# Start-up loads, rotation and weight loads of a four-layer transformer kernel moved between engines and places

**Trace summary.** The page is one execution under the profiler, slowest core; times in us unless marked ns, Lnnn a source line. Parts: engine busy times, 40 slices in busy tenths (PEclk is TensorE's granted clock), DMA queues, the critical chain, the costliest instruction groups (busy, mean ns, idle before and its releaser), DMA issues.

```text
span 1944.6 us, 35914 instructions
## 1 busy us (share of the span) xinstructions
PE 1881.8 (97%) x15282; PEld 1776.9 (91%) x15282; DVE 1208.5 (62%) x1929; ACT 1028.7 (53%) x1832; POOL 53.0 (3%) x53
## 2 busy tenths in 40 slices
PE   5999999999999999999999999999999999899999
PEld 5879999999879999999999789999999987799999
DVE  4566776557566776556676467765456664667643
ACT  4454665445454665446645656554446456556542
POOL 0010000000010000000000000000000000000000
PEclk9999999999999999999999999999999999999999
DMA  7513455455513455453432223454444321344543
GB/s 263 220 67 131 174 200 178 192 205 189 219 66 131 175 213 183 188 207 141 150 109 91 84 109 130 162 186 172 175 172 141 122 96 67 122 152 174 188 181 131
DMA packets 46079, 304.02 MB, mean 156 GB/s; under 512 B 6368, under 2 KB 9184, under 8 KB 9696
## 3 DMA queue, kind: packets, MB, share of 16 engines
q1 hardware_dynamic: 41792, 290.59, 40.9%
q10 hardware_dynamic: 4128, 11.14, 1.5%
HBM read 300.10 MB, written 1.05 MB: 155 GB/s over the span
## 4 chain that ended last, share of the span: by engine, by line
PE 77%; DVE 10%; ACT 6%; issue 4%; DMA 1%; ACTq 1%; DVEq 0%
PE ps L965 66%; DVE units_lo L1889 4%; PE ps L1372 2%; ACT units_hi L1488 2%; ACT e L1633 1%; PE ps L1341 1%; DMA raw_units<-in_stream 1%; PE ps L1241 1%; PE ps L1247 1%; DVE small L2087 1%; PE ps L1288 1%; PE ps L1313 1%; DVE sums L1900 1%; ACT gate L1856 1%; ACT e L1784 0%
## 5 line engine op out<-in xcount | busy, mean ns | idle before, releaser
L1889 DVE TENSOR_TENSOR units_lo<-raw_units,units_hi 128x1024 fp32r<-128x1024 f32 (+2 forms) x548 | 661.5, 1220 | 116.9 <-ACT units_hi L1488 115.7
L1488 ACT ACTIVATE units_hi<-raw_units 128x1024 fp32r<-128x1024 f32 (+2 forms) x548 | 557.8, 1039 | 168.4 <-PE ps L965 152.7
L965 PE MATMUL ps<-h_hi,units_hi 128*128 128x256 f32 (+1 forms) x2512 | 395.5, 290 | 25.8 <-ACT units_hi L1488 20.7
L965 PE MATMUL ps<-h_hi,units_lo 128*128 128x256 f32 (+1 forms) x2512 | 377.5, 283 | 4.7 <-DVE units_lo L1889 4.7
L965 PE MATMUL ps<-h_lo,units_hi 128*128 128x256 f32 (+1 forms) x2512 | 375.7, 283 | 1.1 <-POOL h_lo L2374 1.1
L965 PEld LDWEIGHTS ps<-h_hi,units_hi 128*128 128x128 f32 x2512 | 334.7, 188 | 43.6 <-ACT units_hi L1488 21.6
L965 PEld LDWEIGHTS ps<-h_hi,units_lo 128*128 128x128 f32 x2512 | 332.5, 188 | 7.9 <-DVE units_lo L1889 7.4
L965 PEld LDWEIGHTS ps<-h_lo,units_hi 128*128 128x128 f32 x2512 | 332.1, 188 | 1.7 <-POOL h_lo L2374 1.5
L965 PE MATMUL ps<-ff_hi,units_hi 128*128 128x256 f32 (+1 forms) x1024 | 141.0, 280 | 0.0
L965 PE MATMUL ps<-ff_lo,units_hi 128*128 128x256 f32 (+1 forms) x1024 | 140.9, 280 | 0.0
L965 PE MATMUL ps<-ff_hi,units_lo 128*128 128x256 f32 (+1 forms) x1024 | 140.9, 280 | 0.0
(11 more groups left out here) (381 smaller groups left out, 2263.6 us busy)
## 6 DMA issues: line engine op xcount, KB each, us to landing
raw_units<-in_stream SPq DMA_DIRECT2D x274, 1024.0 KB, 4.8
w_k<-in_w ACTq DMA_DIRECT2D x4, 1024.0 KB, 7.2
w_v<-in_w ACTq DMA_DIRECT2D x4, 1024.0 KB, 16.0
consts<-in_consts SPq DMA_DIRECT2D x1, 1136.0 KB, 14.1
x_res<-in_x SPq DMA_DIRECT2D x1, 1024.0 KB, 6.1
out_x<-x_res SPq DMA_DIRECT2D x8, 128.0 KB, 5.2
consts<-in_consts ACTq DMA_DIRECT2D x1, 928.0 KB, 7.9
merge<-merge ACTq DMA_DIRECT2D x8, 68.2 KB, 2.1
```

The source lines that it names most:

```text
L965: i = matmul(out, stationary, moving, start=start and at == 0, stop=stop and at == len(passes) - 1, skip_group_check=True)
L1488: i = activation(m.hi[:, slot, cols], m.raw[:, u % NRAW, cols], ACT.Copy)
L1889: i = tt(m.lo[:, slot, cols], m.raw[:, u % NRAW, cols], m.hi[:, slot, cols].bitcast(F32), ALU.subtract)
```

**Old kernel.**

- median of 3 runs: 1947.37 us (1944.93 to 1949.41)
- the profiled execution: 1945.92 us, span 1944.6 us
- PE (TensorE matmul) busy: 1881.8 us, 97%
- DVE (VectorE) busy: 1208.5 us, 62%
- ACT (ScalarE) busy: 1028.7 us, 53%
- DMA: 304.02 MB, mean 156 GB/s
- x, issue to landing: 1024.0 KB, 6.1 us, issued at 0.72 us
- first 20 us: DMA share 0.89, 317 GB/s; PE 0.00 us busy
- 45 to 50 us (first layer): DMA share 1.00, 421 GB/s
- 480 to 490 us (second layer): DMA share 1.01, 421 GB/s

**Task.**

```python
def first_block(x, p, ...):          # x: 1 x 256 x 1024, DEPTH = 2
    for i in range(DEPTH):
        h = rmsnorm(x, norm_mix[i])
        z = h @ w_in[i]
        (q_a, kc, vc, ks_, vs_, kw, vw, g_nsa, rq, rk, rv, rg, merge_a, merge_b) = split_cols(z, IN_SPLITS)
        y_a = nsa_mixer(...) @ w_up_nsa[i]       # compresses kc and vc with cmp_w1_k, cmp_w1_v (2048 x 256 each)
        y_b = retention(rq, rk, rv, rg) @ w_up_ret[i]
        mix = jax.nn.sigmoid(merge_a) * y_a + jax.nn.sigmoid(merge_b) * y_b
        x = x + mix @ w_out[i]
        h = rmsnorm(x, norm_mlp[i])
        x = x + jnp.square(jax.nn.relu(h @ w_ff1[i])) @ w_ff2[i]
        gate = jax.nn.sigmoid(rmsnorm(x, norm_ple[i]) @ w_ple_gate[i])
        x = x + gate * (p[i] @ w_ple[i])
    return x

def retention(q_in, k_in, v_in, g_in):           # 4 heads of 128, chunks of the sequence
    q = rope(q_in.reshape(B, S, H, dk), pos)     # halves of 64: x1*cos - x2*sin, x1*sin + x2*cos
    k = rope(k_in.reshape(B, S, H, dk), pos) * (dk ** -0.5)
    ...
```

**Change tried.** Five things are done. (1) ScalarE issues only the start gains and the constants common to both kinds of layer; the meta tokens, the parameters and p go to SyncE's queue behind the third unit, p and the first kind's constants behind the fifth; x comes in two halves. (2) At the start ScalarE scales the eight chunks of x, splits unit 0, takes three squares, splits unit 1, and takes the other five; TensorE waits for each half of a unit by itself. (3) The meta tokens' preparation moves from ahead of the first product into the first layer, between two loads of compressions' weights. (4) The retention's rotation matmul of TensorE is gone; VectorE multiplies the two halves of the partitions, swapped, by the sine (its lower half now has the sign), in two instructions on 64 partitions each in place of one on 128. (5) In the second layer the four loads of the compressions' weights are spread over the end of the first layer; in the first layer two loads stand ahead of the q23 product and two behind it.

```diff
--- before.py
+++ after.py
@@ -73,7 +73,6 @@
                 r[base + a, base + half + a] = 1.0
         return r
 
-    c["rot_ret"] = rotation(128, 64, 0)
     c["rot_diff"] = rotation(128, 32, 0)
     c["rot_mla"] = rotation(96, 16, 64)
     f32 = np.float32
@@ -81,7 +80,7 @@
     inv = f32(10000.0) ** (-np.arange(64, dtype=f32) / f32(64))
     ang = (np.arange(SEQ, dtype=f32)[:, None] * inv[None, :]).astype(f32)
     c["cos_ret"] = np.tile(np.cos(ang).T, (2, 1))
-    c["sin_ret"] = np.tile(np.sin(ang).T, (2, 1))
+    c["sin_ret"] = np.concatenate([np.sin(ang).T, -np.sin(ang).T])
 
     pos = np.arange(TOK2, dtype=f32)
 
@@ -127,7 +126,7 @@
 
 
 BOTH = ("ident", "ones", "blk64", "causal_neg", "eps", "eps64", "eps96")
-FIRST = ("rot_ret", "cos_ret", "sin_ret", "decay", "cmp_neg", "cmp_01", "stack")
+FIRST = ("cos_ret", "sin_ret", "decay", "cmp_neg", "cmp_01", "stack")
 
 
 def const_places(tables):
@@ -209,6 +208,7 @@
 
         self.x_in, self.gains_in, self.both_in, self.first_in, self.second_in = map(
             new, ("x_in", "gains_in", "both_in", "first_in", "second_in"))
+        self.meta_in, self.x_up_in = new("meta_in"), new("x_up_in")
         self.params_in, self.p_in, self.stored = new("params_in"), new("p_in"), new("stored")
         self.w1_in = [new(f"w1_in_{n}") for n in range(4)]
         self.swapped = [new(f"swapped_{n}") for n in range(2)]
@@ -582,17 +582,21 @@
         def normed(key, unit, name, first, **how):
             self.project((key, layer), unit, act, "normed", [(name, first + c, 1.0) for c in range(2)], stage=stage, **how)
 
-        for n in range(4):
-            self.w1_to_come.append(("w1_load", layer, n // 2, n % 2))
+        if layer == 0:
+            self.w1_to_come = self.compressions(layer)
         self.opening([Product(("kv", layer, c), u0, act, "rows", c=c, arg=c, stage=stage) for c in range(2)],
                      [Product(("q01", layer, c), u0 + 1, act, "normed", c=c, arg=("zq", c, 1.0), stage=stage) for c in range(2)])
-        self.load_w1()
+        if layer == 0:
+            self.load_w1()
+            self.put("start_meta")
+            self.load_w1()
         normed("q23", u0 + 2, "zq", 2)
         self.put("z_sum", layer, 0)
-        self.load_w1()
+        if layer == 0:
+            self.load_w1()
+            self.load_w1()
         normed("k", u0 + 3, "zk", 0)
         self.put("z_sum", layer, 1)
-        self.load_w1()
         self.retention_ready = False
         self.filler = self.nsa(layer)
         self.project_tokens(("v", layer), u0 + 4, act, "tokens", [("vtok", n, 0, 128) for n in range(2)], stage=stage)
@@ -635,25 +639,34 @@
         self.mlp(layer, u0 + 30, ("ple", layer))
         u = u0 + 62
         self.flush()
+        if layer < DEPTH - 1:
+            self.w1_to_come = self.compressions(layer + 1)
         for k in range(KC):
             p = Product(("ple", layer, k), u, ("p", layer, None), "ple", c=k, kcs=2, arg=k, by="vs"[k % 2])
             self.product(p, {0: (0,), 4: (1,)}.get(k, ()), ends=k == KC - 1,
                          of_mixers={0: SB_, 1: SB_ + 1, 2: TB_ + 1, 3: YB_, 7: SB_}.get(k))
+        self.load_w1()
         self.pending = stage = ("ple", layer)
         gates = [[Product(("ple_gate", layer, 2 * n + c), u + 1 + n, ("h2", layer, stage), "gated", c=c, arg=2 * n + c, stage=stage)
                   for c in range(2)] for n in range(4)]
         self.opening(*gates[:2], deferred="gate_end")
         for n in range(2, 4):
+            self.load_w1()
             self.flush()
             for c, p in enumerate(gates[n]):
                 halves = {0: (0, 1)} if n == 3 else {0: (0,), 1: (1,)}
                 self.product(p, halves.get(c, ()), [("gate_end", p)], ends=c == 1)
+        self.load_w1()
         self.flush()
         self.put("tables")
 
+    def compressions(self, layer):
+
+        return [("w1_load", layer, kv, half) for kv in range(2) for half in range(2)]
+
     def load_w1(self):
 
-        for _ in range(2 if len(self.w1_to_come) == 2 else 1):
+        if self.w1_to_come:
             self.put(*self.w1_to_come.pop(0))
 
     def nsa(self, layer):
@@ -850,14 +863,14 @@
 
     def program(self):
         for k in range(KC):
-            self.chunk(("in", 0), k)
-            self.flush()
-        for _ in range(AHEAD):
+            self.put("first_chunk", k)
+        squares = (range(3), range(3, KC))
+        for unit in range(AHEAD):
             self.split(0)
-            self.flush()
             self.split(1)
             self.flush()
-        self.put("start_meta")
+            for k in squares[unit]:
+                self.put("first_square", k)
         for layer in range(DEPTH):
             self.first_layer(layer)
         for layer in range(DEPTH, LAYERS):
@@ -926,11 +939,11 @@
             for signal, event in free[b]:
                 yield from pe.wait_ge(signal, event)
 
-    def wait_weights(u, low):
+    def wait_weights(u, low, half=1):
         if low:
-            yield from pe.wait_ge(s.lo_made, (u, 1))
+            yield from pe.wait_ge(s.lo_made, (u, half))
         else:
-            yield from pe.wait_ge(s.hi_made, (u, 1))
+            yield from pe.wait_ge(s.hi_made, (u, half))
 
     def wait_act(act, k, low):
         name, layer, of = act
@@ -960,7 +973,7 @@
         passes = [(part, k) for ks in split for part in range(3) for k in ks]
         for at, (part, k) in enumerate(passes):
             stationary, moving, chunk = sides(k, int(part == 1), int(part == 2))
-            yield from wait_weights(u, part == 1)
+            yield from wait_weights(u, part == 1, 1 if chunks is None else 2 * k // n)
             yield from wait_act(p.act, chunk, part == 2)
             i = matmul(out, stationary, moving, start=start and at == 0, stop=stop and at == len(passes) - 1,
                        skip_group_check=True)
@@ -1166,16 +1179,6 @@
         i.then_inc(*s.applied(("nsa", layer, n)))
         if kind == "keys" and br == 1 and pair == t:
             free[YB_] = [(s.copied_s, ("yn", layer, t))]
-
-    def rope(layer, which, pair):
-        r, name = ((m.rq, "rq"), (m.rk, "rk"))[which]
-        yield from pe.wait_ge(s.first_in, "consts")
-        for c in range(2):
-            yield from pe.wait_ge(s.evac_v, (f"{name}{pair}", layer, c))
-        yield from wait_free(TB_)
-        v = r[:, 2 * pair:2 * pair + 2, :].rearrange("p a t -> p (a t)")
-        matmul(ps[:, TB_, :], m.const("rot_ret"), v, start=True, stop=True).then_inc(*s.rotated(("ret", layer, which, pair)))
-        free[TB_] = [(s.small_v, ("rope_sin", layer, which, pair))]
 
     def ret_scores(layer, n, h):
         yield from wait_free(SB_, SB_ + 1)
@@ -1419,7 +1422,7 @@
 
     do = {"product": product, "opening": opening, "ff2": ff2, "compress": compress, "nsa_norm": nsa_norm, "nsa_gate": nsa_gate,
           "nsa_hidden": nsa_hidden, "nsa_second": nsa_second, "nsa_kc": nsa_kc, "nsa_scores": nsa_scores, "nsa_turn": nsa_turn,
-          "nsa_apply": nsa_apply, "rope": rope, "ret_scores": ret_scores, "ret_turn": ret_turn, "ret_apply": ret_apply,
+          "nsa_apply": nsa_apply, "ret_scores": ret_scores, "ret_turn": ret_turn, "ret_apply": ret_apply,
           "lambda": lambda_, "latent_norm": latent_norm, "key_rope": key_rope, "rope_norm": rope_norm, "key_norm": key_norm,
           "stick_scores": stick_scores, "stick_sums": stick_sums, "stick_apply": stick_apply, "diff_norm": diff_norm}
     for kind, *of in plan.slots:
@@ -1469,13 +1472,7 @@
 
     def begin():
         nc.scalar.dma_start(m.start_gains[:, :], m.ins["start_gains"]).then_inc(*s.gains_in("gains", 16))
-        nc.scalar.dma_start(m.x[:, :, :META], m.ins["meta"]).then_inc(*s.both_in("meta", 16))
         nc.scalar.dma_start(m.consts[:, :m.own0], m.ins["consts"][:, :m.own0]).then_inc(*s.both_in("both", 16))
-        for layer in range(LAYERS):
-            src = m.ins["params1" if layer < DEPTH else "params2"][layer % DEPTH]
-            event = "params" if layer == LAYERS - 1 else ("params", layer)
-            nc.scalar.dma_start(m.params[layer][:, :], src).then_inc(*s.params_in(event, 16))
-        nc.scalar.dma_start(m.p_raw[:, :, :], m.ins["p"][0]).then_inc(*s.p_in(0, 16))
         nc.scalar.preload_act_table_set("natural_log_exp_and_others")
         yield
 
@@ -1491,12 +1488,8 @@
     def chunk(stage, k):
         x, (high, _) = chunk_views(m, stage, k)
         nt = chunk_tokens(stage)
-        if stage == ("in", 0):
-            yield from act.wait_ge(s.x_in, "x")
-            yield from act.wait_ge(s.gains_in, "gains")
-        else:
-            yield from act.wait_ge(s.params_in, "params")
-            yield from act.wait_ge(s.x_done, (stage, k))
+        yield from act.wait_ge(s.params_in, "params")
+        yield from act.wait_ge(s.x_done, (stage, k))
         if k >= 3:
             yield from act.wait_ge(s.sums_v, (stage, k - 2))
         squares = m.sq[:, k % 2, :nt] if k else m.sums[:, TOK2 - nt:]
@@ -1512,10 +1505,25 @@
```

(65 more changed lines are left out.)

**Predicted.** TensorE, busy 97% of the span, was taken as the bound, so time is won only where it idles or sheds work nothing else holds. Terms: -9 + 1 - 1.3 + 4.4 = -4.9 us, giving 1942.5 us, between 1934 and 1947.

**Outcome.** Change in run time: -0.19%.

| | before | after |
|---|---|---|
| median | 1946.99 us (10 runs, 1942.08 to 1949.41) | 1942.18 us (10 runs, 1941.08 to 1943.63) |
| ratio to before | | 0.9981 (95% interval 0.9973 to 0.9989) |
| span of the profiled execution | 1944.6 us | 1940.3 us |

What follows compares the result with a forecast made beforehand.

Steps and rivals of the forecast that it cites:

- Start: Kernel's opening: with fewer ScalarE load issues, both halves of unit 0 are rounded by 11.3 us, not 20.0; gives back 9 us.
- Meta step and crowded loads: Crowded transfers of 40 to 52 us: the moved meta step delays ScalarE in front of them; 1 us lost.
- Compressions' weights: Second layer, 490 to 500 us: sooner loading gives back 1.9 us of TensorE idling, less about 0.6 us; 1.3 us gained.
- The 0.6 us put down for ScalarE's issues at the end of the first layer: Tight end of the first layer: ScalarE's issues of the sooner weight loads cost about 0.6 us.
- Rotation: Retention scores, both layers: VectorE's rotations grow 0.7 us each, scores come 2.2 us later a layer; 4.4 us lost.

**Why the prediction was right in its time, and wrong in two of its terms.**

The time came out as forecast (1942.18 us against 1942.5) by luck: the rotation cost some 6 us more than predicted, and gains that the prediction had with the wrong sign or not at all made up for it. The main cause of the small gain is this: moving the retention's rotation to VectorE takes back most of what the new start gives. The start alone made the kernel 11.9 us faster (ratio 0.9939); the rotation alone made the kernel before 12 us slower (ratio 1.0062), and with the rotation put back on TensorE the changed kernel took 1933.88 us in place of 1942.18. "Lead" below is how far a matmul of TensorE is ahead of the same matmul in the trace of the kernel before.

Start, predicted -9 us, both halves of unit 0 rounded at about 11.3 us: right in its cause and its size, the size in part by luck. ScalarE had issued loads until 11.02 us; now TensorE starts at 11.11 us instead of 20.04. Unit 0 was estimated to land at 9.3 us and its rounding began at 10.00; that TensorE waits for the first half alone, and not for both, which are rounded only at 12.0 us, gave this back.

Meta step and crowded loads, predicted as a loss of 1 us: wrong in sign. Before, a weight unit had stood behind the four loads of 1 MB and TensorE had idled for 1.42 us. In the new order the stream's load is issued at 32.4 us, ahead of three of the four, and that wait is gone; smaller waits behind it give part of it back, so that the lead grows by 0.5 us, and by 0.3 to 0.7 us in the traces of the five kernels with this start, while the kernel whose start is unchanged loses 0.4 us in the same place. The step that failed is that ScalarE's getting there later was counted as a delay, where its being late keeps its own large loads out of the stream's way; this reading comes from the order of the two timelines and is not isolated by a run. The lead also grew by 0.75 us in the opening, but that is the execution's: full pace came 4.6 us behind the first product instead of 6.4 us, and the kernel before with the rotation alone moved, whose start is unchanged, had it after 3.7 us and gained 1.2 us there.

TensorE's wait for each half of a unit, a part of the change to which the prediction gave no term: it holds at later openings too. Near 458, 691, 895 and 1766 us the changed kernel gains 0.2 to 0.5 us each, 1.7 us in all; the kernel with the new start alone gains the same, and the one with the rotation alone moved gains nothing. That the half waits are the cause is a reading of these traces; no run isolates it.

Compressions' weights, predicted -1.3 us: right. TensorE's lead grows by 1.5 us at the place in the second layer where it idled; of the 1.9 us of idle time there 0.7 us was a wait for a low half and stays. The 0.6 us put down for ScalarE's issues at the end of the first layer did not show: the lead grows there by 0.5 us with those loads and without them.

Rotation, predicted as a loss of 4.4 us: that VectorE sets the start of the scores was right, and the size was off by more than a factor of two. TensorE's freed time became a wait of 5.16 us. Each half of the partitions costs as much as all 128 (0.69 us each); the Trainium skill, "VectorE: DVE Perf Modes", section on the TRN2 errata, has 691 ns for an fp32 tensor_tensor of 512 elements a partition, counting elements along a partition alone, and the trace agrees. From the first rotation's place to the first scores the kernel before takes 168.51 - 153.58 = 14.93 us and the changed one 161.16 - 143.36 = 17.80, so 2.9 us a layer instead of the 2.2 predicted (whose own sum, 4 x 0.7 - 3 x 0.22, is 2.14). The difference is the size of one rotation: from the start of the unit's split to the rotation's end VectorE took 157.26 - 154.12 = 3.14 us before and 147.99 - 143.90 = 4.09 us after, 0.95 us more and not 0.7. What the prediction left out altogether, and so put at nothing, is the second part. TensorE's clock fell to the lower level, 1.2 GHz, in its wait of 5.16 us (granted clock 0.50 from 160 to 165 and from 600 to 605 us), and from the first head's scores to the second's it took 166.88 - 161.16 = 5.72 us instead of 172.08 - 168.51 = 3.57: 2.2 us more, and 2.5 us more in the second layer. Lateness and clock together are the whole loss of lead at the retention, 5.0 us in the first layer and 5.3 in the second. The Trainium skill, "TensorE: Matmul & The Clock Gate", section "What's actually happening", says that the gate sets the clock by how busy TensorE has been; the trace agrees, as the clock falls in this wait, and in the kernel before, where TensorE does not wait for the rotations, it stays full through both retentions.

Two runs show that lateness and clock are both at work. With useless matmuls put where the rotation's had stood, which fill part of the wait, the scores come as late, and yet the kernel took 1939.8 us (ratio 0.9963, interval 0.9950 to 0.9975, against 0.9981, interval 0.9973 to 0.9989): in the first layer the wait was 2.84 us, the clock stayed full and the loss was 2.9 us instead of 5.0. With one sine product of 128 partitions in place of two of 64 (which leaves out the swap of the halves and VectorE's wait for the products' end) it took 1931.24 us, no lead was lost at either retention, and the clock stayed full there. So the longer work per rotation on VectorE is the root, and the clock nearly doubles its price.

The sum forecast was -4.9 us. As the leads in the traces have it, the start gave 8.9 us, the sooner full pace 0.75, the first layer's loads 0.5, the half waits 1.7 and the second layer's loads 1.5, and the rotation took 10.3 back; that makes a gain of 3.1 us of the 4.3 that the trace has at its last product, and the other 1.2 us are not assigned. A reader should take from the good total only that the range was wide enough.

**What to carry to other kernels.**

When work moves from the busiest engine to another, price it at the next point where the busiest engine waits for that other one, not by the work freed: here VectorE went from 0.22 us of idle time a step to none, and the longer rotations reached the scores. Then ask how long the resulting wait is, because a TensorE that stood still for 5 us also ran most of the next 5 us at half clock here; useless matmuls in the wait gave back 2.4 us by the medians here, with intervals that touch. At the start of a kernel, let the engine that the first product waits for issue almost nothing: here eight issues, the squares taken ahead of the first split, and the wait for a whole unit had together cost 8.9 us.

**What the runs showed of the hardware that I had not expected.**

The same wait need not bring the same clock: in one execution TensorE waited 2.84 us in the first layer with the granted clock at 1.00 behind it, and 2.86 us in the second with the clock at half behind it (0.66 as the mean of 600 to 605 us). With waits of 5.14 to 5.17 us the clock fell every time, four of four, in two kernels and two layers each. Shorter waits went both ways. Two waits of 2.51 and 2.67 us, in the run with one sine product, left the clock full. In the last layer every kernel, the one before too, has a wait of 2.46 us (it ends between 1602 and 1631 us), and in all seven traces a short stretch of half clock begins within 1.1 us of its end; the wait of 2.59 us at the same line in the layer before it is met by such a stretch in three of seven. The kernel before has, in its timeline and in the stretch:

```profile
1616.77 1.41 PE L1372 MATMUL ps<-mv,consts 128*128 128x256 f32 x4 [2.46 <-DVE rn L2296]
```

```profile
1615.00:1620.00 5.00, 3.23 (x12) 2.79 (x13) 3.18 (x6) 1.82 (x3) 0.00 (x0) 0.70 0.29 116
```

The rounding of the eight chunks was also not one run of work: its two halves waited 2.29 and 0.46 us for the two halves of x, and neither wait reached TensorE, which waited for the unit.
